# Projecting the scaled input, with the norm's root and the shift brought in when a product leaves PSUM

**Trace summary.** How to read it: one execution, slowest core, us unless ns; L and a number is a source line. 1 busy time by engine, 2 the same in 40 slices (tenths; PEclk the granted TensorE clock), 3 DMA queues, 4 the chain that set the end, 5 groups by cost and what they waited for, 6 DMA issues and landing times. The chain is left out here.

```text
span 858.1 us, 10659 instructions; the slowest of 8 cores (844.3 to 858.1 us)
## 1 busy us (share of the span) xinstructions
PE 796.4 (93%) x4049; PEld 646.6 (75%) x4049; DVE 454.1 (53%) x898; ACT 338.7 (39%) x578; POOL 35.1 (4%) x33
## 2 busy tenths in 40 slices
PE   4948999999999999999999877999999799999998
PEld 3846788887788878888888634565677799999997
DVE  2536887535547755212000175887758655555554
ACT  1316766432224431103110153756755544444441
POOL 0023110000000000000000000000212000000000
PEclk9999999999999999999999988999999999999999
DMA  8884774374342788411167496888644466665521
GB/s 234 250 236 145 236 245 136 99 232 121 114 139 83 223 273 238 138 48 49 50 99 129 119 283 217 263 298 272 238 154 175 141 204 196 196 196 196 178 71 49
DMA packets 113463, 149.31 MB, mean 174 GB/s; under 512 B 8340, under 2 KB 87253, under 8 KB 111317
## 3 DMA queue, kind: packets, MB, share of 16 engines
q1 hardware_dynamic: 109344, 135.30, 52.6%
q0 software_dynamic: 3264, 12.58, 4.5%
q10 hardware_dynamic: 806, 0.77, 0.4%
HBM read 129.55 MB, written 19.08 MB: 173 GB/s over the span
## 5 line engine op out<-in xcount | busy, mean ns | idle before, releaser
L842 PE MATMUL ps_p<-w_hi,h_hi 128*128 128x512 f32 x544 | 219.7, 404 | 3.3 <-DVE w_lo L677 1.8
L842 PE MATMUL ps_p<-w_hi,h_lo 128*128 128x512 f32 x544 | 213.7, 393 | 0.0
L842 PE MATMUL ps_p<-w_lo,h_hi 128*128 128x512 f32 x544 | 213.3, 392 | 0.0
L842 PEld LDWEIGHTS ps_p<-w_hi,h_hi 128*128 128x128 f32 x544 | 107.1, 197 | 24.0 <-issue 2.3
L842 PEld LDWEIGHTS ps_p<-w_hi,h_lo 128*128 128x128 f32 x544 | 107.1, 197 | 21.0
L842 PEld LDWEIGHTS ps_p<-w_lo,h_hi 128*128 128x128 f32 x544 | 107.4, 197 | 18.9
L563 ACT COPY done<-ps_p 128x512 f32<-128x512 f32 x32 | 18.7, 587 | 147.5 <-PE ps_p L842 99.6
L1742 PE MATMUL ps_h<-h_hi,w_hi 128*128 128x256 f32 x256 | 71.7, 280 | 2.4 <-PEq L1395 2.4
L1704 DVE TENSOR_TENSOR w_lo<-w_raw,w_hi 128x2048 fp32r<-128x2048 f32 x15 | 34.4, 2292 | 71.2 <-ACT w_hi L1672 71.2
L1742 PE MATMUL ps_h<-h_lo,w_hi 128*128 128x256 f32 x256 | 71.6, 280 | 0.0
L1742 PE MATMUL ps_h<-h_hi,w_lo 128*128 128x256 f32 x256 | 71.6, 280 | 0.0
(11 more groups left out here) (164 smaller groups left out, 1185.8 us busy)
## 6 DMA issues: line engine op xcount, KB each, us to landing
w_raw<-in_mlp_w SPq DMA_DIRECT2D x32, 1024.0 KB, 6.3
ada_late<-in_w_ada SPq DMA_DIRECT2D x16, 1024.0 KB, 6.4
bias<-bias_row SPq DMA_DIRECT2D x8, 2048.0 KB, 12.9
ada_early<-in_w_ada SPq DMA_DIRECT2D x8, 1024.0 KB, 14.7
k_t<-done SPq DMA_DIRECT2D x32, 256.0 KB, 2.8
v<-done SPq DMA_DIRECT2D x32, 256.0 KB, 2.8
k_keys<-k_t SPq DMA_DIRECT2D x32, 256.0 KB, 5.7
v_keys<-v SPq DMA_DIRECT2D x32, 256.0 KB, 7.2
```

What stands on the lines that cost most here:

```text
L842: mm = nc.tensor.matmul(ps[u.n % 4][:], h[:, d, tokens], w[:, d], start=(d == 0 and k == 0), stop=(d == DB - 1 and k == 2))
```

**Timings so far.**

- median of 3 runs: 855.63 us (855.56 to 858.29)
- the profiled execution: 859.88 us
- its span on the slowest core: 858.1 us
- spans of the 8 cores: 844.3 to 858.1 us
- TensorE matmul busy: 796.4 us, 93%
- VectorE busy: 454.1 us, 53%
- ScalarE busy: 338.7 us, 39%
- GpSimd busy: 35.1 us, 4%
- read and written by one core: 129.55 MB and 19.08 MB

**Reference program.**

```python
mod = silu(c) @ w_ada + b_ada            # 6 parts of 1024
shift1, scale1, gate1, shift2, scale2, gate2 = split(mod, 6)
h = rms_norm(x, norm_mix) * (1 + scale1) + shift1      # x: 2048 x 1024
q, k, v = split(h @ w_qkv, 3)
q = rms_norm(q per head, q_gain) / 8
k = rms_norm(k per head, k_gain)
y = differential_attention(q, k, v, rel_bias, lambdas) @ w_o
x = x + gate1 * y
h = rms_norm(x, norm_mlp) * (1 + scale2) + shift2
out = x + gate2 * (relu(h @ w1) ** 2 @ w2)
```

**Patch.**

- The operand of the products is x times the gain and (1 + scale), without root and without shift. The output of a unit becomes root * product + b, where root is one number for each token and b the row shift @ w. VectorE does that in one operation when the unit leaves PSUM. The rows b are summed by VectorE over the eight loaded weight blocks (`shifted`) and spread by one matmul with ones (`spread_shift`).
- The roots come from the x that is loaded for the products: ScalarE squares it, VectorE sums over the eight blocks, one matmul with a column of ones sums over the partitions. The row copy of x is no longer loaded in this stage.
- The order of chunks is v, k, k, q, q, v. Units 0 to 3 are computed together, block by block, with the second half of the scale summed in between; the outputs of units 0 to 6 are copied aside by ScalarE until root and shift are there.
- x comes in groups of 512 tokens, each in two halves. Its low part is `x * affine - high` in one VectorE operation, in place of two.
- The weight chunks after the first, the later x and the later modulation columns are loaded on the GpSimd queue. The low parts of the first weights are made by VectorE, not by GpSimd.
- The lambdas come with the small vectors; the two gates are turned by a TensorE transpose before they are stored.

```diff
-    for chunk, (kind, half) in enumerate((k, h) for k in "kqv" for h in range(D // BANK)):
+    units, normed = [], 0
+    for chunk, (kind, half) in enumerate((("v", 0), ("k", 0), ("k", 1), ("q", 0), ("q", 1), ("v", 1))):
...
+    PEND = 7
+    SPREAD_AFTER = 8
+    SUM_AFTER = {6: 2, 7: 3}
+    ROOTS_AFTER = {5: 0, 7: 1, 9: 2, 12: 3}
...
             def _(sp):
...
+                for half in range(2):
+                    load_ada(2 * half)
+                    load_ada(2 * half + 1)
+                    load_x(sp, 0, half)
+                    for d in range(half * RAW, (half + 1) * RAW):
+                        sp.dma_start(raw(d), w_v[:, d, columns(0)]).then_inc(w_in[d // 2], 16)
+                for half in range(2):
+                    load_x(sp, 1, half)
+                    load_ada(ADA_BUFS + 2 * half)
+                    load_ada(ADA_BUFS + 2 * half + 1)
...
             def _(pool):
...
+                def load_w(chunk):
+
+                    before = chunk - 2 if chunk == W_CHUNKS - 1 else chunk - 1
+                    pool.wait_ge(w_lo_ok, (before + 1) * DB)
+                    pool.wait_ge(shift_ok, (before + 1) * DB)
+                    if chunk == W_CHUNKS - 2:
+                        pool.wait_ge(acc_ok, DB * (EARLY + LATES))
...
+                    for d in range(DB):
+                        pool.dma_start(raw_of(chunk, d), w_v[:, d, columns(chunk)]).then_inc(w_next_in[d // 2], 16)
...
-                for d in range(DB):
-                    pool.wait_ge(w_hi_ok, d + 1)
-                    nc.gpsimd.tensor_tensor(w_lo[:, d], w_raw[:, d % RAW], f32(w_hi[:, d]), ALU.subtract
-                                            ).then_inc(w_lo_ok, 1)
+                pool.wait_ge(ada_in[ADA_BUFS - 1], 16 * 2)
                 for g in range(2, GROUPS):
-                    load_rows(pool, g)
-                    load_x(pool, g)
+                    for half in range(2):
+                        load_x(pool, g, half)
+                load_w(1)
+                for u in units:
+                    if u.first and 1 <= u.chunk <= 2:
+                        load_w(u.chunk + 1)
+                    for m in LATE_LOAD_AT.get(u.n, ()):
+                        load_late(m)
+                    if u.n == AHEAD_OF_Q:
+                        load_w(W_CHUNKS - 2)
+                    if u.n == FIRST_Q:
+                        load_w(W_CHUNKS - 1)
...
             def _(act):
...
+                def scaled_hi(g, d):
...
+                    nc.scalar.activation(group(h_hi, g, d), x_part(d), ACT.Copy, scale=keep.affine[:, 0, d:d + 1]
+                                         ).then_inc(hhi_ok, 1)
...
+                def held(u):
+
+                    act.wait_ge(unit_mm, u.n + 1)
+                    nc.scalar.copy(pend(u), ps[u.n % 4][:]).then_inc(pend_ok, 1)
+
+                def x_squares(g, half):
+
+                    if g == GROUPS - 1:
+                        act.wait_ge(hlo_ok, DB * g + HB * (half + 1))
+                    nc.scalar.activation(x_square(g, half), xg[:, half], ACT.Square).then_inc(xsq_ok, 1)
...
             def _(dve):
...
+                def scaled_lo(g, d):
+
+                    dve.wait_ge(hhi_ok, DB * g + d + 1)
+                    nc.vector.scalar_tensor_tensor(out=group(h_lo, g, d), in0=x_part(d), scalar=keep.affine[:, 0, d:d + 1],
+                                                   in1=f32(group(h_hi, g, d)), op0=ALU.mult, op1=ALU.subtract
+                                                   ).then_inc(hlo_ok, 1)
+
+                def x_sums(g):
+
+                    dve.wait_ge(xsq_ok, 2 * g + 2)
+                    if g >= 2:
+                        dve.wait_ge(root_mm, g - 1)
+                    nc.vector.tensor_reduce(summed(g), squares_of(g), mybir.AxisListType.X, ALU.add).then_inc(xsum_ok, 1)
...
+                def shifted(chunk, blocks):
...
+                        else:
+                            dve.wait_ge(shift_ok, chunk * DB + d)
+                            a = nc.vector.scalar_tensor_tensor(out=out, in0=raw_of(chunk, d), scalar=shift, in1=out,
+                                                               op0=ALU.mult, op1=ALU.add)
+                        a.then_inc(shift_ok, 1)
...
+                def whole(u):
...
+                    src = pend(u) if u.n < PEND else ps[u.n % 4][:]
+                    nc.vector.scalar_tensor_tensor(out=output_of(u) if u.kind == "v" else kn[:], in0=src,
+                                                   scalar=root[:, at:at + 1], in1=shift_b[:], op0=ALU.mult, op1=ALU.add
+                                                   ).then_inc(whole_ok, 1)
...
+                sum_early(0)
...
+                affine(0)
+                for d in range(HB):
+                    scaled_lo(0, d)
+                    split(0, d)
+                sum_early(1)
+                affine(1)
+                for d in range(HB, DB):
+                    scaled_lo(0, d)
+                    split(0, d)
+                x_sums(0)
+                for d in range(DB):
+                    scaled_lo(1, d)
...
+                sum_early(2)
+                sum_early(3)
+                x_sums(1)
+                for d in range(DB):
+                    scaled_lo(2, d)
+                shifts(0)
+                shifted(0, range(HB))
+                shifts(1)
+                shifted(0, range(HB, DB))
+                for n in range(2):
+                    roots(n)
+                for u in units:
...
+                    if u.n == PEND:
+                        x_sums(2)
+                        roots(2)
+                    if u.n == 2 * GN + 2:
+                        for d in range(DB):
+                            scaled_lo(3, d)
+                        x_sums(3)
+                        roots(GROUPS - 1)
...
+                    whole(u)
...
             def _(pe):
...
+                for d in range(DB):
+                    if d == HB:
+                        early_columns(1)
+                    pe.wait_ge(hlo_ok, d + 1)
+                    pe.wait_ge(w_lo_ok, d + 1)
+                    for u in units[:4]:
+                        mm = block_of(u, d)
+                        if d == DB - 1:
+                            mm.then_inc(unit_mm, 1)
+                for u in units[4:]:
                     product(u)
...
+                    if u.n in SUM_AFTER:
+                        early_columns(SUM_AFTER[u.n])
+                    if u.n in ROOTS_AFTER:
+                        square_sums(ROOTS_AFTER[u.n])
+                    if u.n == SPREAD_AFTER:
+                        spread_shift(0)
```

More of the change, by code:

```diff
@@ L382, in _, with load_ada @@
             def _(sp):
[L383 to L407, removed]
+                def load_ada(n):
+                    m, half = divmod(n, 2)
+                    if n >= ADA_BUFS:
+                        sp.wait_ge(acc_ok, DB * ((n - ADA_BUFS) // 2) + HB * (half + 1))
+                    at = slice(EARLY_COLUMN[m], EARLY_COLUMN[m] + BANK)
+                    sp.dma_start(ada[:, n % ADA_BUFS], ada_v[:, half * HB:(half + 1) * HB, at]
+                                 ).then_inc(ada_in[n % ADA_BUFS], 16)
                 def store(u):
@@ L455, in _ @@
-                    if u.n == ROWS_DONE:
-                        for d in range(RAW, DB):
-                            load_w(1, d)
                     if u.n == HAND_ON:
                         hand_on()
-                        sp.wait_ge(mod_all, 1)
-                        with nc.allow_non_contiguous_dma(reason="columns of small vectors, as rows"):
-                            for n, first in enumerate((2 * DB, 5 * DB)):
-                                sp.dma_start(scr.gates[n].rearrange("(b p) -> p b", p=P), keep.mod[:, first:first + DB]
-                                             ).then_inc(shared.gates_out, 16)
+                        sp.wait_ge(exp_a, 3)
@@ L465, in _ @@
+                        for n, first in enumerate((2 * DB, 5 * DB)):
+                            sp.dma_start(scr.gates[n].rearrange("(b p) -> b p", p=P), kn[first:first + DB, 0:P]
+                                         ).then_inc(shared.gates_out, 16)
                 for u in units[-2:]:
@@ L597, in _ @@
-                for u in units[2:]:
+                for half in range(2):
+                    for d in range(half * HB, (half + 1) * HB):
+                        scaled_hi(0, d)
+                        split(0, d)
+                    if half == 0:
+                        for n in range(2):
+                            act.wait_ge(x_in[n], 16)
+                            x_squares(0, n)
+                act.wait_ge(row_out, 16)
+                for half in range(2):
+                    for d in range(half * HB, (half + 1) * HB):
+                        scaled_hi(1, d)
+                    x_squares(1, half)
@@ new lines, in _ @@
+                for u in units[:PEND - 1]:
+                    held(u)
+                x_deviations(0)
```

(142 more changed lines are left out.)

660 lines of the change are left out of this document (309 added, 351 removed).

**After the run.** Run time went up by 0.62%.

The changed kernel is 0.6% slower: 1.0062 of the time before, interval 1.004 to 1.0084. Its runs, without those in which one die was disturbed at a lower clock, took 859.66 to 862.54 us, those of before 855.56 to 858.29.

The account below looks back on a forecast made before the run. TensorE was taken to bound the projection: first product near 25 us, 12 and 6 us of stalls, end near 457 instead of 485. Of these 28 us, 24 were kept, giving 832 us, range 821 to 846.

Parts of the forecast that it names:

- the two short query chunks: Projection: stalls of some 6 us, since VectorE must sum shifts and split weights within 11 us.
- small matmuls: Projection's remaining work: transposes and column sums put at 37 us, beside 54 units at 294 us.
- the 24 us that were forecast: Whole kernel: of the 28 us by which the projection was to end earlier, 24 were kept, for the hand-over.
- the start: Before the projection: about 4 MB wanted instead of the full loads, so first product near 25 us instead of 66.9.
- The step that failed: Projection: a unit of 24 matmuls takes 5.45 us; unit 13 ends near 120 us, remaining 54 units take 294.
- The stall count up to unit 13: Units 8 to 12: TensorE waits in order for shift spreads and square sums, 12 us of stalls.
- A square sum of 128x4096: VectorE reduction early in the projection: 4 to 5 us, from 0.68 us for 512.
- "The strongest way to be slower": Ahead of unit 12: GpSimd queue descriptors slow 60 VectorE operations by 0.7 us each, 872 us; slower had chance 0.12.

**Why the prediction was wrong.**

The prediction let the projection start some 40 us earlier, counted 12 us of stalls up to the fourteenth unit (unit 13) and 6 at the two short query chunks, and so had the projection end near 457 us, 28 earlier, and the kernel take 832 us. "Full clock" below means a core that never stood at 0.81 of the clock.

- **Main cause.** The earlier start, 42.5 us, was won as forecast and all given back before the last product. On six cores at full clock TensorE then had 23.6 us more of waits (30.7 for 7.1), 12.3 us more of products below full clock behind them, and 9.4 us more of small matmuls: 45.3 us, so that the last product came 2.9 us later (483.5 for 480.6 us, means over cores). Of 29.5 us of waits on one core 25 end with VectorE, which took on square sums, shift rows and the emptying of PSUM.
- **What shows it.** With the square sums cut to an eighth the kernel took 6 to 11 us less on cores of the same clock; with the shift rows of the last two weight chunks cut 6 to 9 less; with both 13 to 16; with the loads of weights and late modulation columns held behind the value stores as well 17 to 21. On four full-clock cores that is 831.7 us, for 852.9 with the change and 848.5 before it. So 17 of the 24 us that were forecast were there, behind VectorE; but these kernels leave out work that the result needs.
- **Right: the start.** The forecast put the first product near 25 us; it came at 21.7 to 24.4. Its way to be slower, that GpSimd's queue slows VectorE, did not occur: 512-wide operations took 0.69 to 0.75 us. (Its price was misread too: the slowed operations were 256 wide and took 1.05 us for 0.49, so 0.56 more and not 0.7; and 60 times 0.7 on 832 is 874 us, not 872.)
- **The step that failed: nothing was put for the clock behind a wait.** Unit 13 was to end near 120 us and ended at 134 on one full-clock core. The waits up to there were 14.9 us, near the 12 counted. What was missing were 12.1 us of products below full clock, put at nothing, and 3.4 us of small matmuls (7.4 for 4). Over the whole projection that core waited 29.5 us for the 18 counted, and its slow and small matmuls took 60.9 us for 41 (the 4, and 37 taken over from the kernel before): with a start 1 us early and a sum of 117 rounded to 120, these are the 27 us by which the end was missed. After 6.9 us of waiting, matmuls started every 0.43 us for 5 us, at 1.2 GHz. With the waits filled by dummy products the clock between 23 and 160 us rose from 0.88 to between 0.94 and 0.98 on full-clock cores, and 7 us of slow products went. The Trainium skill, page "TensorE: Matmul & The Clock Gate", section "Part 1: The HAM clock gate", says that half clock is the default state and that activity lifts it; the trace agrees, with 0.50 at 104 to 110 us.
- **The stall count up to unit 13 was near in part by luck.** A square sum of 128x4096 was set at 4 to 5 us, though eight times the 0.68 us that it was worked out from is 5.4, and took 7.0 to 7.6, four times. The same sum over one block took 0.68 us: eight blocks cost 10.5 times one. On that core only two of the four made TensorE wait, 6.9 and 1.1 us.
- **A wait behind unit 13 was missed.** The sum left out that VectorE, once it empties PSUM, also waits for the store that frees its buffer: 5.5 us at 137 us on that core. TensorE then waited 6.0 us for the next column sum from VectorE's queue, 4.1 to 6.8 on the six cores. Square sums and store stand in that queue one behind the other; with the loads held behind the stores alone the kernel took 0 to 3 us less.
- **Not priced: small matmuls.** The column products of the square sums took 4.9 us, the spreads of the shift rows 4.9; both were taken as free. With smaller changes elsewhere that made 9.4 us.
- **The short query chunks** were set at 6 us of stalls. They took 7.5 us of waits and, by an estimate from the clock there (0.86 from 360 to 410 us), 5 to 7 us of slower matmuls.
- **"The strongest way to be slower"** was the wrong one: not longer operations on VectorE, but more of them in a queue that TensorE follows in order. With the first product 35 us later TensorE still waited 24.1 us, and the last product came 23 us later.
- **Open: a clock of 0.81.** In the first profile of the changed kernel two cores of eight, in later runs on other chips nearly all, ran at 0.81 for some 160 us, mostly from about 30 to 190 us. That is worth 6 to 10 us of a core's span. The profile of the kernel before shows it on no core. Of its 232 later core spans 206 had a mean clock of 0.984 or more; 11 had 0.934 to 0.961 and 15 less, and of these no trace was kept, so it is not shown that 0.81 comes with the change alone. With 0.81 on nearly all cores the later runs came to 1.0144 of before, instead of 1.0062. It had a part in the 1.0062 too: of the three runs behind that number, the one with all cores at full clock took 859.66 us, for 855.56 to 858.29 before, and in the two at 862.5 the slowest core had a mean clock of 0.940 and 0.959. It is not the whole loss, by that run and by the 852.9 us of full-clock cores for 848.5 before, which is a comparison between chips; in the two profiled executions the mean spans were about equal (851.8 for 852.5). The start 35 us later left it off 18 of 40 cores, for 2 of 32, and cost 22 us. What sets it off was not settled.

**What to carry to other kernels.**

An earlier start is worth only what the slowest queue behind it lets through: add up, stage by stage, what each engine must do before the next block of matmuls may run, and price a reduction over blocks that lie apart by a measured one of that size. Price a wait on TensorE above its own length: here 23.6 us more of waits brought 12.3 us more of products below full clock. Who empties PSUM inherits the wait for the store, so count that wait in its queue; moving the work to an engine with a shorter queue was not tried here.

**What was not expected of the hardware.**

- A granted clock of 0.81 on some cores, also in stretches without a wait (170 to 176 us on core 7), with 1.00 on their neighbours in the same run. The Trainium skill, page "TensorE: Matmul & The Clock Gate", section "Seeing it yourself", speaks of a current limit that takes a whole die to 13/16 of the clock. The size agrees, 0.81; the extent does not, as cores 6 and 7 had it and 4 and 5 of the same die had not.
- Each such stretch in the traces lasted 158 to 164 us, short falls to half clock within it included, came and went on both cores of a pair together (0 and 1, 2 and 3, and so on), and the early ones ended while dense products went on. It stood from 28 to 191 us in the changed kernel, from 64 to 227 with the late start, from 114 to 274 on two cores with the loads behind the stores, and on some cores a second time, as from 678 to 842 us with the last shift rows short. Ten of the 11 core spans of the kernel before in the table's second column had a mean clock some 0.033 under the others': that would fit one such stretch (an estimate: 0.19 of 160 us is 30 us, 0.035 of 860).
- The dense products at the end of the projection ran at 0.98 to 1.00 on every core in the kernel before (410 to 480 us), and at 1.00 in the changed kernel (420 to 470 us): dense work alone did not bring it.
- A reduction over eight blocks that lie apart took 7.0 to 7.6 us for 4096 elements a partition, 1.8 ns each, against 1.33 for 512 elements in order (0.68 us). Whether the distance between the blocks is the reason was not tried.
